# A reordered list of work units and loads, with two small units of unread products, in a transformer layer on eight cores

## The edit

The lists WORK and LOADS are replaced by others. All the old units are still there, once each, in another order, and two units of filling are added, `fi.2` in the first tenth of the list and `fi.3` after the scores of head 6 have begun. A filling unit multiplies an identity with itself into a PSUM bank, and nothing reads the product; it is cut from four matmuls of 512 columns to two. In the loads `m.5` goes ahead of `m.6`, `v` ahead of `u`, `x.P0` comes after `m.4` instead of ahead of it, `m.11` ahead of `x.P1`, and some MLP weights (`w1`, `w2`) change places. Core of the diff (the first rows of WORK, which hold the stretch to about 150 us, the third from its end, and LOADS):

```diff
 WORK = [
-    "lT.S cT.S.1 cT.S.0 ctx K.S.0.512 sq.O.0 kr.S qr.0 K.S.1.0 V.S.0 V.S.1 qs.0 rq.0 V.S.2 sq.O.1 V.S.3 K.S.0.0 q.S.2 sq.O.2 qs.1 sq.O.3 qr.1 q.S.3 xr.O",
-    "q.S.1 V.S.4 xn.O.0 xn.O.1 q.S.0 V.S.5 s.S.0.0 s.S.0.1 q.S.6 xn.O.2 xn.O.3 rq.1 s.S.0.2 pv.S.0.0 pv.S.0.1 h.O.0 s.S.1.0 q.S.7 h.O.1 h.O.2 s.S.1.1 h.O.3",
-    "K.S.1.512 park.0 h.O.4 pv.S.0.2 s.S.1.2 h.O.5 pv.S.1.0 s.S.2.0 park.1 pv.S.1.1 h.O.6 pv.S.1.2 h.O.7 s.S.2.1 pv.S.2.0 K.S.2.0 lat.O.0 lat.O.1 s.S.2.2",
-    "K.S.2.512 lat.O.2 pv.S.2.1 q.S.4 pv.S.2.2 q.S.5 park.2 s.S.3.0 s.S.3.1 lat.O.3 s.S.3.2 ms.O lr.O v.S.0 v.S.1 v.S.2 pv.S.3.0 s.S.4.0 K.S.3.0 ln.O",
-    "pv.S.3.1 s.S.4.1 vs.S.0 u.S.0 pv.S.3.2 s.S.4.2 park.3 v.S.3 vs.S.1 u.S.1 vs.S.2 u.S.2 vs.S.3 u.S.3 pv.S.4.0 lT.O K.S.3.512 park.4 kr.O s.S.5.0 vr.S",
-    "pv.S.4.1 V.S.6 pv.S.4.2 s.S.5.1 vn.S.0 V.S.7 vn.S.1 pv.S.5.0 s.S.5.2 m.4.0 s.S.6.0 vn.S.2 vn.S.3 sq.P0.0 pv.S.5.1 sq.P0.1 K.S.3.768 s.S.6.1 pv.S.5.2",
-    "sq.P0.2 park.5 m.6.0 s.S.6.2 m.5.0 sq.P0.3 pv.S.6.0 xr.P0 V.S.8 pv.S.6.1 s.S.6.3 sgu.S.0 s.S.6.4 xn.P0.0 xn.P0.1 sgu.S.1 pv.S.6.2 V.S.9 m.7.0 s.S.7.0",
-    "xn.P0.2 pv.S.6.3 s.S.7.1 xn.P0.3 den.S.6 pv.S.6.4 sgu.S.2 h.P0.0 h.P0.1 h.P0.2 h.P0.3 h.P0.4 s.S.7.2 pv.S.7.0 h.P0.5 pv.S.7.1 s.S.7.3 m.6.1 m.7.1",
-    "h.P0.6 h.P0.7 pv.S.7.2 K.S.0.768 pv.S.7.3 lat.P0.0 s.S.7.4 lat.P0.1 K.S.1.768 lat.P0.2 lat.P0.3 pv.S.7.4 s.S.0.3 ms.P0 m.8.0 den.S.7 s.S.0.4 lr.P0",
...
-    "h2.5 h2.6 h2.7 fin.P0.3 aT.P1.3",
+    "cT.S.1 cT.S.0 lT.S ctx kr.S qs.0 sq.O.0 K.S.0.512 K.S.1.0 qr.0 q.S.1 K.S.0.0 V.S.0 sq.O.1 q.S.3 rq.0 V.S.1 sq.O.2 V.S.2 fi.2 sq.O.3 xr.O qr.1 q.S.2",
+    "q.S.0 qs.1 q.S.4 xn.O.0 xn.O.1 xn.O.2 V.S.3 V.S.4 xn.O.3 V.S.5 s.S.0.0 s.S.0.1 q.S.6 rq.1 pv.S.0.0 h.O.0 h.O.1 s.S.0.2 h.O.2 s.S.1.0 pv.S.0.1 park.0",
+    "q.S.5 pv.S.0.2 h.O.3 s.S.1.1 K.S.1.512 s.S.1.2 h.O.4 pv.S.1.0 h.O.5 h.O.6 pv.S.1.1 s.S.2.0 h.O.7 pv.S.1.2 s.S.2.1 K.S.2.512 lat.O.0 lat.O.1 lat.O.2",
+    "s.S.2.2 K.S.2.0 park.1 lat.O.3 pv.S.2.0 s.S.3.0 pv.S.2.1 pv.S.2.2 ms.O s.S.3.1 q.S.7 lr.O s.S.3.2 pv.S.3.0 park.2 ln.O v.S.0 pv.S.3.1 v.S.1 s.S.4.0",
+    "K.S.3.0 s.S.4.1 pv.S.3.2 vs.S.0 park.3 v.S.2 vs.S.1 u.S.0 K.S.3.512 v.S.3 s.S.4.2 vs.S.2 u.S.1 u.S.2 u.S.3 vs.S.3 pv.S.4.0 s.S.5.0 lT.O kr.O vr.S",
+    "pv.S.4.1 V.S.6 K.S.3.768 V.S.7 vn.S.0 pv.S.4.2 vn.S.1 s.S.5.1 m.4.0 park.4 vn.S.2 vn.S.3 s.S.5.2 m.6.0 sq.P0.0 pv.S.5.0 park.5 s.S.6.0 V.S.8 sq.P0.1",
+    "m.6.1 sq.P0.2 pv.S.5.1 s.S.6.1 sq.P0.3 pv.S.5.2 pv.S.6.0 s.S.6.2 xr.P0 sgu.S.0 sgu.S.1 m.5.0 xn.P0.0 xn.P0.1 s.S.6.3 xn.P0.2 pv.S.6.1 fi.3 V.S.9",
+    "s.S.6.4 pv.S.6.2 s.S.7.0 pv.S.6.3 s.S.7.1 pv.S.6.4 xn.P0.3 den.S.6 h.P0.0 h.P0.1 h.P0.2 s.S.7.2 sgu.S.2 m.7.0 h.P0.3 pv.S.7.0 h.P0.4 m.7.1 h.P0.5",
+    "s.S.7.3 pv.S.7.1 pv.S.7.2 h.P0.6 h.P0.7 K.S.0.768 s.S.7.4 pv.S.7.3 lat.P0.0 K.S.1.768 lat.P0.1 lat.P0.2 lat.P0.3 ms.P0 s.S.0.3 m.8.0 s.S.0.4 den.S.7",
+    "pv.S.7.4 m.8.1 lr.P0 s.S.1.3 ln.P0 pv.S.0.3 pv.S.0.4 s.S.1.4 K.S.2.768 s.S.2.3 pv.S.1.3 den.S.0 s.S.2.4 pv.S.1.4 sgu.S.3 s.S.3.3 pv.S.2.3 cT.P0.0",
...
+    "h2.3 h2.4 aT.P1.0 h2.5 h2.6 h2.7 aT.P1.3 fin.P0.3",
 ]

 LOADS = [
-    "m.2 bs m.1 m.3 lat.0 lat.1 c ones ctx uqr x.O m.6 u v m.5 x.P0 m.4 m.7 m.10 m.8 m.9 x.P1 m.11 o r.S r.P0.0 w2.0 r.P0.1 w1.0 w1.1 w2.1 w1.3 w2.2 w1.2",
-    "w1.5 w2.4 w1.4 w2.3 w2.5 w1.6 w1.7 w2.6 w2.7",
+    "m.2 bs m.1 m.3 lat.0 lat.1 ones c ctx uqr x.O m.5 m.6 v u m.4 x.P0 m.7 m.10 m.8 m.9 m.11 x.P1 o r.S w2.0 r.P0.0 w1.1 r.P0.1 w1.0 w2.1 w1.3 w2.2 w1.5",
+    "w1.2 w2.4 w2.3 w1.4 w2.5 w1.6 w1.7 w2.6 w2.7",
 ]
@@ filling(k)
             claim(b, ("fi", k))
-            for _ in range(4):
+            for _ in range(2):
                 pe.matmul(b.ap[:, 0:512].rearrange("p (j n) -> p j n", j=4), ident_bf[:, :], ident_bf[:, :].unsqueeze(1).to_broadcast([128, 4, 128]), start=True, stop=True)
```

## The program it belongs to

```
mod   = silu(cond) @ w_mod + b_mod            # 6 x 1024: shift, scale, gate, twice
h     = rms(x) * (1 + scale_a) + shift_a
cq, ckv, kr, u, v = split(h @ w_in)           # 256 | 128 | 32 | 512 | 512
q     = rms(cq) @ w_uq                        # 8 heads of 64 + 32
k,val = expand(rms(ckv), kr, w_ukv)           # latents: rope, and cached context keys ahead
attn  = softmax(q k^T / sqrt(96)) val
sgu   = gelu(u) * (w_sgu applied to layernorm(gelu(v)) in chunks of 128, + b_sgu)
x     = x + gate_a * rms(concat(attn, sgu) @ w_o)
h     = rms(x) * (1 + scale_f) + shift_f
y     = x + gate_f * rms(square(relu(h @ w_ff1)) @ w_ff2)
outputs: y for both token sets, and ckv, kr of the context tokens
```

## Where the time went without the edit

| what | value |
|---|---|
| median of three runs | 630.97 us |
| the profiled execution's own time | 629.65 us |
| its span, slowest core (core 7); all cores | 628.6 us; 619.9 to 628.6 us |
| mean granted TensorE clock, core 7; all cores | 0.962; 0.962 to 0.976 |
| TensorE busy | 577.9 us (92%) |
| VectorE, ScalarE, GpSimd busy | 319.2, 285.4, 37.9 us |
| chain that ended last, by engine | PE 77%, issue 6%, ACT 6%, DMA 5%, DVE 3% |

### One profiled run, no edit

The page is one execution under the profiler, slowest core; times in us unless marked ns, Lnnn a source line. Parts: engine busy times, 40 slices in busy tenths (PEclk is TensorE's granted clock), DMA queues, the critical chain, the costliest instruction groups (busy, mean ns, idle before and its releaser), DMA issues.

```text
span 628.6 us, 13331 instructions; the slowest of 8 cores (619.9 to 628.6 us)
## 1 busy us (share of the span) xinstructions
PE 577.9 (92%) x4304; PEld 356.6 (57%) x4304; DVE 319.2 (51%) x735; ACT 285.4 (45%) x616; POOL 37.9 (6%) x83
## 2 busy tenths in 40 slices
PE   2698798987989999889999999999999999999996
PEld 1443454554545554555666666666666666667762
DVE  4717837548588897745422533533163343326332
ACT  3437879847586268633532422332142233214231
POOL 6030100020010011110100000000000000000000
PEclk9898999589899999879999999999999999999999
DMA  7999993699726149999994110030011003001001
GB/s 180 171 171 231 168 235 64 101 161 231 136 96 146 30 118 186 165 168 169 172 171 83 68 35 1 35 68 1 1 68 34 2 1 102 1 1 68 2 1 68
DMA packets 28335, 61.46 MB, mean 98 GB/s; under 512 B 16865, under 2 KB 18157, under 8 KB 24174
## 3 DMA queue, kind: packets, MB, share of 16 engines
q0 software_dynamic: 9072, 48.32, 40.7%
q1 hardware_dynamic: 19198, 12.29, 7.5%
HBM read 86.23 MB, written 6.96 MB: 148 GB/s over the span
## 4 chain that ended last, share of the span: by engine, by line
PE 77%; issue 6%; ACT 6%; DMA 5%; DVE 3%; POOL 1%; SPq 1%; ACTq 0%; DVEq 0%; POOLq 0%
PE ps L816 26%; PE ps L830 22%; PE ps L785 5%; DMA w_lat_bf<-w_lat 5%; PE ps L843 4%; PE ps L681 3%; PE ps L732 3%; PE ps L592 2%; PE ps L689 2%; PE ps L628 2%; ACT PT L995 1%; PE ps L756 1%; PE ps L533 1%; SPq L1759 1%; PE ps L507 1%
## 5 line engine op out<-in xcount | busy, mean ns | idle before, releaser
L816 PE MATMUL ps<-h2T,w 128*128 128x256 bf16 x1536 | 197.0, 274 | 2.6 <-ACT rl L1060 1.4
L816 PEld LDWEIGHTS ps<-h2T,w 128*128 128x128 bf16 x1536 | 149.9, 98 | 58.0 <-issue 4.6
L1060 ACT ACTIVATE rl<-ps 128x256 f32<-128x256 f32 x192 | 73.5, 384 | 192.5 <-PE ps L816 185.6
L830 PE MATMUL ps<-w,hid 128*128 128x512 bf16 x640 | 160.2, 379 | 0.0
L1536 DVE TENSOR_TENSOR hid<-rl 128x256 bf16<-128x256 f32 x166 | 69.9, 424 | 138.6 <-ACT rl L1060 133.5
L830 PEld LDWEIGHTS ps<-w,hid 128*128 128x128 bf16 x640 | 62.3, 98 | 47.6
L995 ACT ACTIVATE PT<-ps 128x1024 bf16<-128x1024 f32 x56 | 56.0, 1021 | 19.9 <-PE ps L732 12.4
L785 PE MATMUL ps<-w_o_bf,catT 128*128 128x512 bf16 x192 | 46.1, 387 | 1.7 <-DVE qTP L1382 1.2
L1068 ACT ACTIVATE junk<-ps 128x512 bf16<-128x512 f32 x24 | 14.4, 602 | 37.3 <-PE ps L830 23.9
L785 PEld LDWEIGHTS ps<-w_o_bf,catT 128*128 128x128 bf16 x192 | 18.6, 99 | 22.2 <-issue 4.0
L843 PE MATMUL ps<-w,kept 128*128 128x512 bf16 x104 | 26.2, 379 | 0.0
(11 more groups left out here) (286 smaller groups left out, 684.9 us busy)
## 6 DMA issues: line engine op xcount, KB each, us to landing
w<-w_ff POOLq DMA_DIRECT2D x16, 1024.0 KB, 19.8
wmB<-w_mod POOLq DMA_DIRECT2D x8, 1024.0 KB, 20.8
wmA<-w_mod POOLq DMA_DIRECT2D x4, 1024.0 KB, 20.6
xfP<-xp POOLq DMA_DIRECT2D x8, 512.0 KB, 17.7
xfS<-xs POOLq DMA_DIRECT2D x4, 512.0 KB, 9.7
xfO<-xs POOLq DMA_DIRECT2D x4, 512.0 KB, 14.7
w_o_bf<-w_o POOLq DMA_DIRECT2D x1, 2048.0 KB, 14.4
x<-xs POOLq DMA_DIRECT2D x4, 512.0 KB, 6.3
```

The costliest lines, as they stand in the source:

```text
L816: mm = pe.matmul(b.ap[:, 0:256], w1[fc // 4][:, kc, (fc % 4) * 128:(fc % 4 + 1) * 128], h2T[sg % 2][:, kc, :], start=kc == 0, stop=kc == 7)
L830: mm = pe.matmul(b.ap, hid[r][:, i * 128:(i + 1) * 128], w2[fc // 4][:, fc % 4, half * 512:(half + 1) * 512], start=fc == 0, stop=fc == 31)
L1060: act.activation(out=rl[fc % 2][:, :], in_=b.ap[:, 0:256], func=AF.Relu).then_inc(b.out_act.mark(("f1", sg, fc)))
```

## Measured

Run time went down by 1.1%.

The changed kernel takes 622.53 us (median of four runs, 621.51 to 625.92) against 631.18 us (median of four, 630.05 to 632.14) on the same chip. By the medians it is faster by 8.65 us. The ratio of the two is put at 0.9887, 95% interval 0.9853 to 0.9921, which is 7.1 us (5.0 to 9.3); so the gain is certain and its size is known to some 2 us. The profiled execution took 621.51 us; the span of the slowest core went from 628.6 us (core 7) to 620.4 us (core 0), and the mean span of the eight cores from 624.4 to 618.0 us.

A forecast was written before the change was run, and what follows sets the result against it. The prediction took TensorE, busy without a break at full clock from about 280 us, as the bound; 631.0 - 4 (clock) - 0.5 (idle) + 0.9 (filling) = 627.4, taken as 628.0 us for the slowest core, range 621.5 to 635.5.

The forecast's parts named there:

- What bounds the kernel: From about 280 us on, TensorE is busy without a break at full clock, and the change touches nothing there.
- The clock term: In 100 to 140 and 260 to 280 us, both clock falls stay but shorten by some 4 us of 15.6 us shortfall.
- The waits: TensorE idle time of about 8.6 us in three windows between 100 and 280 us; a new order saves 0.5 us.
- The filling: Two filling units add four matmuls of 512 columns on TensorE, 0.22 us each, 0.9 us at most.
- The slowest core: The slowest of eight cores counts and each can fall at another place, so 627.4 us was taken as 628.0.
- The rival: Closer S gate projections start the fall earlier, some 10 us longer, costing up to 5 us: 635.5 us; slower: chance 0.30.

## Review

### Why the prediction was right in direction and too small in size

The main cause of the measured 8.65 us (5.0 to 9.3 us by the interval of the ratio) is TensorE's clock. With the new order the eight cores are at half clock for less time ahead of the MLP: time at full speed that wasn't granted fell from 18.2 to 10.4 us per core, 7.8 us, while the mean span fell by 6.5 us and the slowest core's by 8.2 us. Of the 6.5 us, 5.3 are busy time of TensorE, whose work had not shrunk, and 1.1 are idle time. The 7.8 us are an upper bound of what the clock gave, since a wait that falls into a stretch at half clock costs no more for it. The small change in idle time hides two larger ones: between the latent projections of P0 (to about 137 us) and the first out-projection of S (about 178 us) TensorE was idle for 2.1 us less, and ahead of the latents a gap of 3.4 us on the mean opened, so that the part up to there was idle for 0.8 us more.

**What bounds the kernel.** The forecast held the MLP, from about 280 us on, for untouched. That was right: from its first product to the end the cores took 358.1 us before and 358.5 us after. All of the change fell into the first 270 us.

**The clock term was mis-sized: 4 us predicted, 7.8 us measured.** The prediction took all of its clock gain from two places, 100 to 140 us and 260 to 280 us, and there it expected the falls to stay but shorten by 4 us. They did shorten: the time not granted went from 7.9 to 4.5 us in 100 to 140 us and from 4.4 to 2.7 us in 240 to 285 us, 5.1 us together. It left out the short falls between them, near 178 and 198 us, of which seven of eight cores had at least one; their window of 165 to 210 us went from 2.9 us to 0.0. With only the order behind P0's latents new, the kernel took 624.16 us, 6.9 us less than before; with only the order up to there new, 629.6 us, 1.5 us less. So most of the gain came from behind the long fall that looked dearest. That the measured time still lay in the stated range of 621.5 to 635.5 us, 1.0 us from its lower end, is owed to the width of the range and not to the working of this term.

**Why the falls between went away** is shown in part. Two units were moved in the old order, a modulation unit of two-column products away from another, and eight dense products to the end of a run of small units: the clock was 1.00 in 165 to 210 us on all eight cores. So where these units stand decides over the falls in the old order. That took the time to 628.9 us only, from 630.56 us (ratio 0.9981, interval 0.9958 to 1.0004), and the mean span of the cores by 1 us for 3 us of clock; one of the moved units now waits 1.4 us. The opposite edit in the new order brought one fall back on two of eight cores and the other on none, and cost 2.4 us against the changed kernel's median, with overlapping intervals. With the new order up to about 190 us and the old one behind it, the fall near 178 us was gone on all cores, but the next one was twice as long on five of them, and the window lacked 2.7 us as against 2.9. So the neighbourhood of a fall is a cause; it isn't the only one, and a fall taken away can come back in the next. Every new order also gives the units other PSUM banks, and which of the two does it is not told apart.

**The waits: 0.5 us predicted, 1.1 us measured, and the sign was mixed.** Between P0's latents and the out-projection the part shortened by 2.6 us on the mean, 2.1 us of it idle time and 0.2 us clock, as waits for VectorE's copies went (0.7 us of 1.2 us at the first out-projection, 0.7 us at the last queries). Adding the new order of this part to that of the first took the mean span of the cores down by another 3.0 us, for 1.0 us of clock. Up to P0's latents a gap of 3.4 us on the mean opened ahead of the first of them, where the cores had waited 0.6 us or less, one of them 1.6 us more. So the part that got 2.8 us of clock back became only 1.2 us shorter. The gap also brought a clock fall of its own: in 100 to 140 us the old long fall shrank from 7.7 to 2.2 us not granted, and a new one that begins in or behind such a gap took 2.3 us on the mean, on seven of the eight cores. With the old order up to that point a gap of over 1 us was there on one core of eight (1.4 to 2.9 us) in each of three kernels; with the new one, on five to eight cores. No engine and no load is named for it in the profile, but a packet of the instruction queue is: in the traces of ten kernels the gap over 1.2 us at these latents is there 43 times, and each time TensorE goes on 1.2 to 1.9 us after a packet of 16 KB on that queue has ended. So it is a wait for instructions, by the order of time; no run changed the fetch alone, and why it comes late stays open. The order of loads alone doesn't decide it, as with the old loads five of the eight cores still had 1.6 us or more.

**The filling: 0.9 us at most, right.** Without it the changed kernel took 622.14 us against 622.53 us, less than the runs can tell apart, and the clock was nearly the same. Six such units in the old order made it 3.7 us slower.

**The slowest core.** The forecast added 0.6 us because each core can fall at another place. In the profiled executions the slowest core gained more than the mean, 8.2 against 6.5 us, so this term had the wrong sign.

**The rival,** a longer fall because the gate projections of S stand closer together, did not come: in 100 to 140 us the clock rose on seven of eight cores. Its price didn't add up either: 631.0 + 5 us of longer fall + 0.9 us of filling is 636.9 us, not the 635.5 us that closed the range.

The Trainium skill, page "TensorE: Matmul & The Clock Gate", section "A second HAM failure mode: psum-queue depth-cycling", describes for another kernel short idle times between groups of matmuls that are frequent enough for the clock to go back and forth between its two levels. The trace of the kernel before agrees: ahead of the fall near 180 us core 0 had two short waits (0.73 and 1.23 us) with 48 products of two columns around them.

### What to carry to other kernels

Where a kernel is bound by TensorE, add up one minus the granted clock over all cores and over every part, short falls too: here two short falls of a few us at half clock, hidden in a mean clock of 0.97, held nearly as much (2.9 us) as was won in the long one (3.4 us). Here both were taken away by moving two units, but look for the wait that the moved unit meets (1.4 us), and at the next fall, which can grow; twelve unread products, some of them between units that ran without a gap, cost more than they gave. A clock gain in a part is not a time gain until the waits of that part are read as well, and where TensorE waits for nothing that is named, look when the packets of the instruction queue landed.

### What the runs showed of the hardware that was not expected

Cores that run the same program, each on its own data, had 0.962 to 0.976 of the clock in one execution, and after the change 0.976 to 0.988. The falls come at almost the same place of the work on most cores, yet one core of eight had none near 178 and 198 us. With the first of these two falls gone, the second lasted twice as long on five cores. The long fall could not be filled away with twelve matmuls in its approach (7.9 to 6.0 us not granted there, 17.8 to 17.4 us over the whole span of all executions), while two moved units cleared another place wholly (2.9 to 0.0 us, and 17.7 to 14.6 us over the whole span). And a gap of up to 4.3 us can stand ahead of a TensorE group with no wait for an engine or a load; in the same place it was 1.5 us on another core of the same execution. A packet of the instruction queue ends 1.5 to 1.8 us before TensorE goes on, on every one of the eight cores, and seven of them fell to half clock in or behind such a gap.
